# Differential attention in a hybrid layer: the scores of the new unit move between the two value passes in TensorE's order

## The chip, the cores and the metric

The kernel runs on the 8 cores of one Trainium2 chip, one batch element per core, with no exchange between them. The metric is the device time of one execution in microseconds, taken from the slowest core; the median of the runs counts.

## What is computed

One layer: RMSNorm of x, one input projection, three head groups, one output projection with the residual, and a final RMSNorm. The three groups are an mLSTM (chunkwise recurrence), differential causal attention, and cross-attention to a memory of 256 rows. The change touches the second group alone. Cut to it, the reference is:

```python
# D_MODEL 1024, SEQ 4096, 4 heads, q and k of width 64 in two maps, v of width 128
for j in range(S_ // Q_BLOCK):                     # 128-query blocks
    lo, hi = j * Q_BLOCK, (j + 1) * Q_BLOCK
    s = einsum('bhmqd,bhmkd->bhmqk', q[:, :, :, lo:hi], k[:, :, :, :hi]) * scale
    mask = arange(hi)[None, :] <= arange(lo, hi)[:, None]
    p = softmax(where(mask, s, -inf), axis=-1)
    pd = p[:, :, 0] - lam * p[:, :, 1]             # difference of the two maps
    outs.append(einsum('bhqk,bhkd->bhqd', pd, v[:, :, :hi]))
od = rmsnorm(concat(outs), dnorm_g) * (1 - lam_init)
y_d = od * silu(z_d)                               # q, k, v, z_d: columns of h @ w_in
```

## The kernel before

The program has three stages: the mLSTM with the first projections (to about 404 us of the profiled span), the differential attention (404 to 1140 us, function `diff_stage`), and the cross-attention with the output projection (the rest). Only `diff_stage` is changed.

**Units.** The attention is cut into 544 units `(h, sg, kp)`: head, segment of 256 queries, pair of 128-key tiles. A segment `sg` has the units `kp = 0..sg`; its last one, `kp == sg`, is the diagonal one and is masked. A unit `u` goes through four steps:

- `scores(u)`, TensorE, 4 matmuls (L1133) of 64 rows by 256 queries, two maps by two key tiles, into one half of four PSUM banks. Two halves alternate, so `scores(s)` waits on `d_exp` until the exponentials of unit `s-2` have been taken.
- the exponentials, ScalarE, one instruction (L1222) into one of four buffers `pt`.
- `values(u, False, ...)`, the first pass over the values, TensorE, 8 matmuls (L1147; 6 in a diagonal unit, which also waits for VectorE's mask, L1331). Each matmul takes 64 of the 128 keys in its rows: the upper half of the rows works for one map, the lower half for the other, side by side.
- `values(u, True, ...)`, the second pass, as many matmuls, with the maps exchanged between the halves. It adds into the same two PSUM banks (4 and 5), so TensorE waits on `d_ph` until the first pass of the same unit has landed. The stretch from the end of a unit's first pass to its second is called its **joint** below.

After the diagonal unit of a segment VectorE copies banks 4 and 5 to `osb` (`take_o`, L1261), and only then may the first pass of the next segment's unit `kp == 0` write there (`d_oev`). This is the **change of segment**; there are 64 segments.

**Pieces.** The projections of q, k, v and the gate for later segments are cut into pairs, and each pair into six pieces of 4 to 15 matmuls (L1080, L1083) that are put into six iterations in a row. The table `PAIR_AT` says which iteration `s` has a piece; 348 of the 544 have one, the last at 490. A pair's first piece waits until VectorE has emptied banks 6 and 7 of what stood there (L1236, L1241, L1245, L1249, L1303). Every second pair's end gives ScalarE a tanh (L1212). `TURN_AT` gives 32 iterations a transposition of a finished segment pair (L1169).

**The order.** Each engine works its own list in order. TensorE's list is written by one loop over `s`. In iteration `s` stand the scores of unit `s`, the second pass of unit `s-3`, the first pass of unit `s-2`, and a piece if there is one. A piece comes at the iteration's end, except at a change of segment (`early`: unit `s-2` has `kp == 0`), where it comes ahead of the first pass. Since matmuls wait in order, an instruction that waits holds everything behind it on TensorE. The loop goes on for some iterations after the last scores, and there the scores are simply missing.

Of the kernel before, what the change touches and what calls it, by code (L numbers as in the profile page):

```python
# [918 lines left out]
def diff_stage(nc, sbuf, sem, ps, psw, win_v, part, mask_bf, ident_bf, hT, ydT, cstt,  # L919
# [9 lines left out]
    NS = len(UNITS)  # L929
# [8 lines left out]
    s, free_at, npair, nturn = 0, 0, NPRO // 2, 0  # L938
# [41 lines left out]
    with ExitStack() as es, nc.Block() as block:  # L980
# [15 lines left out]
        def keys(h, t0, n):  # L996

            return shared[:, 2 * (h % 2) + t0 // 2048, 2048 + t0 % 2048:2048 + t0 % 2048 + n]

        def pair(s):  # L1000
            return psw[:, (s % 2) * 1024:(s % 2 + 1) * 1024].rearrange("p (m f) -> p m f", m=2)
# [46 lines left out]
        def _(pe):  # L1048
# [5 lines left out]
            def ready(kind, i):  # L1054
                pe.wait_ge(d_rfree[bank(kind, i)], nth(kind, i))
# [31 lines left out]
            def pair_piece(p, i):  # L1087

                a, b = 2 * p, 2 * p + 1
                swapped, c0, c1 = PIECES[i]  # L1090
                if i == 0:
                    h, blk, j = JOBS[a]
                    if blk == 0:
                        pe.wait_ge(d_w[h % 2][j], 16 * (h // 2 + 1))
                        pe.wait_ge(d_w[h % 2][j + 1], 16 * (h // 2 + 1))
                    for x in (a, b):
                        if nth("job", x) > 1:
                            pe.wait_ge(d_rfree[bank("job", x)], nth("job", x) - 1)
                if swapped and c0 == 0:
                    pe.wait_ge(d_jp, p - NPRO // 2 + 1)  # L1100
                for c in range(c0, c1):
                    if not swapped:
                        if JOBS[a][2] == 2:
                            half_product(b, 1, c, c == 0, False)
                            m = half_product(a, 0, c, c == 0, False)
                        else:
                            half_product(a, 0, c, c == 0, False)
                            m = half_product(b, 1, c, c == 0, False)
                    else:
                        mb = half_product(b, 0, c, False, c == 7)  # L1110
                        m = half_product(a, 1, c, False, c == 7)
                if not swapped and c1 == 8:
                    m.then_inc(d_jp, 1)
                if swapped and c1 == 8:
                    mb.then_inc(d_rot, 1)
                    m.then_inc(d_rot, 1)

            def scores(s):
                h, sg, kp = UNITS[s]
                n = 8 * h + sg // 2  # L1120
                if s >= 2:
                    pe.wait_ge(d_exp, s - 1)
                else:
                    for b in (2 * s, 2 * s + 1):
                        pe.wait_ge(d_rfree[b], PRO_BANKS[b])
                if s == START[n]:
                    for j in range(2):
                        ready("job", 4 * n + j)
                f = 256 * (sg % 2)
                for i in range(2):  # L1130
                    for m in range(2):
                        r = slice(64 * m, 64 * m + 64)
                        x = pe.matmul(pair(s)[:, m, 256 * i:256 * (i + 1)], lhsT=keys(h, (2 * kp + i) * 128, 128)[r, :],  # L1133
                                      rhs=qdb[n % NQ][r, f:f + 256], start=True, stop=True, skip_group_check=True)
                x.then_inc(d_qk, 1)

            def values(u, second, flip):

                h, sg, kp = UNITS[u]
                diag = kp == sg  # L1140
                for i, t in ((0, 0), (0, 1), (1, 0), (1, 1)):
                    if diag and (i, t) == (1, 0):
                        continue
                    for rows in range(2):
                        m = rows ^ flip
                        r = slice(64 * rows, 64 * rows + 64)
                        x = pe.matmul(ps[4 + m][:, 129 * t:129 * (t + 1)],  # L1147
                                      lhsT=ptb[u % NP][r, m, 256 * i + 128 * t:256 * i + 128 * (t + 1)],
                                      rhs=V1b[h % 2][r, 2 * kp + i, :], start=not second and kp == 0 and (i, t) == (0, 0),
                                      stop=second and diag and i == t, skip_group_check=True)  # L1150
                x.then_inc(d_pv if second else d_ph, 1)

            def values_ready(u):
                h, sg, kp = UNITS[u]
                n, q = 8 * h + sg // 2, 16 * h + sg
                if kp == sg:
                    pe.wait_ge(d_mask, NDIAG[u] + 1)
                else:
                    pe.wait_ge(d_exp, u + 1)
                if u == START[n]:  # L1160
                    ready("job", 4 * n + 2)
                if kp == 0 and q >= 1:
                    pe.wait_ge(d_oev, 2 * q)

            def turn(n):
                pe.wait_ge(d_on, 4 * n + 4)
                o = take("turn", n)[:].bitcast(BF16)
                for t in range(4):
                    x = pe.transpose(out=o[:, t * 128:(t + 1) * 128], in_=onb[n % 2][:, t, :], identity=ident_bf[:])  # L1169
                x.then_inc(d_rot, 1)  # L1170

            def cross_ahead():

                pe.wait_ge(d_exp, NS)
                for j, ahead in ((0, c_pq), (1, c_pz)):
                    pe.wait_ge(c_w[0][j], 16)
                    for c in range(8):
                        m = pe.matmul(ps[j][:], lhsT=cross_weights(shared, 0, j)[:, c, :], rhs=hT[:, c, 0:512],
                                      start=c == 0, stop=c == 7, skip_group_check=True)
                    m.then_inc(ahead, 1)  # L1180
# [2 lines left out]
                project(i)  # L1183
            pe.wait_ge(d_init, 1)
            for s in range(LASTIT):
                if s < NS:
                    scores(s)
                early = 2 <= s < NS + 2 and UNITS[s - 2][2] == 0
                if 3 <= s < NS + 3:
                    pe.wait_ge(d_ph, s - 2)  # L1190
                    values(s - 3, True, s % 2)
                if early and s in PAIR_AT:
                    pair_piece(*PAIR_AT[s])
                if 2 <= s < NS + 2:
                    values_ready(s - 2)
                    values(s - 2, False, s % 2)
                if s == LASTIT - 1:
                    cross_ahead()
                if s in TURN_AT:
                    turn(TURN_AT[s])  # L1200
                if not early and s in PAIR_AT:
                    pair_piece(*PAIR_AT[s])
# [505 lines left out]
```

## Time and profile before

| what | value |
|---|---|
| median of 3 runs | 1479.02 us (1478.11 to 1554.49) |
| profiled execution: its own time | 1480.65 us |
| profiled execution: span of the slowest core | 1479.1 us (cores 1462.2 to 1479.1) |
| attention stage in that span | 404 to 1140 us, 736 us |
| TensorE matmuls busy, whole span | 1301.6 us, 88% |
| ScalarE busy | 954.2 us, 65% |
| VectorE busy | 750.1 us, 51% |
| exponentials (L1222) | 544, 541.3 us busy, 1029 ns each |
| value matmuls (L1147) | 8448, 366.4 us busy, 221 ns each |
| score matmuls (L1133) | 2176, 225.4 us busy, 276 ns each |

A row of the timeline merges instructions of one kind that follow each other: its first number is the start in us, its second the time to the end of the last. Matmuls are pipelined, so the second number holds the way through the array of the last one, while the start of the next row tells when TensorE went on. Times are therefore read from start to start. `PEld` are the weight loads ahead of the matmuls.

### The profile page before, as it was taken

To read this page: it belongs to the slowest core of one execution; us is meant where nothing else is said; L and a number is where in the kernel's file an instruction comes from. 1 tells how busy PE (TensorE), PEld (TensorE's weight loads), DVE (VectorE), ACT (ScalarE), POOL (GpSimd) and SP (SyncE) were. 2 spreads that over 40 slices of the span, in tenths; PEclk is the share of its full clock that TensorE was granted. 3 is DMA by queue.
4 is the path that set the end of the run, shared out by engine and by line. 5 is a ranking of instruction groups with operands and counts; after the bars stand their busy time and mean duration, and the time that the engine had idled before them with its cause. 6 is when DMAs were issued, how large, how long until landed. Compare 5 with 4: busy or idle time off the path is not lost. (4 is left out here: it accounts for less than half of the span.)

```text
span 1479.1 us, 48745 instructions; the slowest of 8 cores (1462.2 to 1479.1 us)
## 1 busy us (share of the span) xinstructions
PE 1301.6 (88%) x18336; PEld 882.5 (60%) x18336; DVE 750.1 (51%) x2158; ACT 954.2 (65%) x1551; POOL 315.1 (21%) x464
## 2 busy tenths in 40 slices
PE   3899799988789998789987999979987999999997
PEld 2455355554467777577765778857775444444543
DVE  3644378898454332543325433264232756666664
ACT  3543488887267887578866778857796544445452
POOL 6642188888200000000010000010001100000000
PEclk9999899999899999899998999989999999999999
DMA  9961000041000003000030000030003714433323
GB/s 200 233 176 43 1 2 2 4 42 16 2 2 4 3 4 31 2 3 4 3 31 2 3 3 4 3 31 2 3 3 31 129 58 138 132 120 120 124 84 111
DMA packets 72625, 70.56 MB, mean 48 GB/s; under 512 B 30288, under 2 KB 64208, under 8 KB 72400
## 3 DMA queue, kind: packets, MB, share of 16 engines
q1 hardware_dynamic: 39120, 52.34, 11.2%
q0 software_dynamic: 33280, 15.10, 8.8%
q8 instruction: 156, 2.56, 0.7%
q14 instruction: 69, 0.57, 0.1%
HBM read 65.75 MB, written 16.78 MB: 56 GB/s over the span
## 5 line engine op out<-in xcount | busy, mean ns | idle before, releaser
L1222 ACT ACTIVATE pt<-psw 128x1024 bf16<-128x1024 f32 x544 | 541.3, 1029 | 179.8 <-PE psw L1133 167.9
L1147 PE MATMUL psw<-V,pt 64*128 64x129 bf16 x8448 | 366.4, 221 | 66.0 <-DVE osb L1261 62.0
L1147 PEld LDWEIGHTS psw<-V,pt 64*128 64x128 bf16 x8448 | 304.4, 96 | 114.2 <-issue 109.3
L1080 PE MATMUL psw<-hT,shared 64*128 64x512 bf16 x1392 | 263.1, 380 | 7.0 <-DVE qd L1241 3.4
L1133 PE MATMUL psw<-qd,shared 64*128 64x256 bf16 x2176 | 225.4, 276 | 16.5 <-issue 6.8
L1039 POOL TENSOR_TENSOR dsm<-dsm,dmhalf 128x4 f32<-128x4 f32 x32 | 32.3, 1009 | 711.0 <-DVE dsm L1288 711.0
L1133 PEld LDWEIGHTS psw<-qd,shared 64*128 64x128 bf16 x2176 | 111.8, 95 | 62.6 <-issue 30.6
L1083 PE MATMUL psw<-shared,hT 64*128 64x128 bf16 x1856 | 134.4, 219 | 0.0
L370 PE MATMUL psw<-hT,wm_bf 128*128 128x512 bf16 x512 | 124.3, 387 | 4.9 <-DMA wm_bf<-w_in 2.3
L1463 PE MATMUL psw<-hT,shared 128*128 128x512 bf16 x496 | 118.0, 382 | 0.0
L1083 PEld LDWEIGHTS psw<-shared,hT 64*128 64x128 bf16 x1856 | 112.1, 95 | 0.0
L1261 DVE COPY osb<-psw 128x258 f32<-128x258 f32 x128 | 48.5, 420 | 99.4 <-PE psw L1147 98.6
L1331 DVE TENSOR_TENSOR pt<-pt,mask_bf 128x512 bf16<-128x512 bf16 x64 | 27.2, 425 | 139.7 <-ACT pt L1222 139.7
L1080 PEld LDWEIGHTS psw<-hT,shared 64*128 64x128 bf16 x1392 | 82.5, 94 | 22.2 <-issue 10.1
L1425 POOL TENSOR_TENSOR ss<-ss,omhalf 128x1 f32<-128x1 f32 x32 | 17.8, 557 | 302.4 <-ACT ss L1571 302.4
L1560 ACT ACTIVATE th<-psw 128x512 f32<-128x512 f32 x32 | 19.1, 598 | 93.4 <-PE psw L1463 93.4
L370 PEld LDWEIGHTS psw<-hT,wm_bf 128*128 128x128 bf16 x512 | 47.2, 99 | 53.9 <-issue 10.0
L1463 PEld LDWEIGHTS psw<-hT,shared 128*128 128x128 bf16 x496 | 47.6, 99 | 52.2 <-issue 1.6
L1245 DVE CAST V<-psw 128x512 bf16<-128x512 f32 x32 | 22.1, 691 | 102.0 <-PE psw L1083 57.4
L1518 PE MATMUL psw<-shared,xmy 128*128 128x512 bf16 x256 | 65.7, 379 | 1.2 <-DVE yc L1617 1.2
L1518 PE MATMUL psw<-shared,ydT 128*128 128x512 bf16 x256 | 65.7, 379 | 0.0
L1518 PE MATMUL psw<-wo,yc 128*128 128x512 bf16 x256 | 65.7, 379 | 0.0
(212 smaller groups left out, 2102.3 us busy)
## 6 DMA issues: line engine op xcount, KB each, us to landing
hT<-x SPq DMA_DIRECT2D x32, 512.0 KB, 6.3
out<-hT SPq DMA_DIRECT2D x32, 512.0 KB, 3.3
shared<-w_in POOLq DMA_DIRECT2D x24, 256.0 KB, 6.6
kT<-x SPq DMA_DIRECT2D x9, 512.0 KB, 6.8
zs<-x SPq DMA_DIRECT2D x8, 512.0 KB, 6.2
scr<-x SPq DMA_DIRECT2D x8, 512.0 KB, 6.9
vc<-x SPq DMA_DIRECT2D x7, 512.0 KB, 6.9
shared<-w_kv POOLq DMA_DIRECT2D x8, 256.0 KB, 10.2
```

What stands on the lines that cost most here:

```text
L370: m = pe.matmul(o[:], lhsT=lhs(c), rhs=rhs(c), start=c == 0, stop=c == 7, skip_group_check=True)
L1039: pool.tensor_tensor(out=rstd(n), in0=rstd(n), in1=mhalf[:], op=ALU.pow).then_inc(d_pow, 1)
L1080: return pe.matmul(o[:], lhsT=wd[r, c, :], rhs=hT[r, c, b * 512:(b + 1) * 512], start=start, stop=stop, skip_group_check=True)
L1083: m = pe.matmul(o[:, tt * 128:(tt + 1) * 128], lhsT=hT[r, c, (4 * b + tt) * 128:(4 * b + tt + 1) * 128], rhs=wd[r, c, :], start=start and ...
L1133: x = pe.matmul(pair(s)[:, m, 256 * i:256 * (i + 1)], lhsT=keys(h, (2 * kp + i) * 128, 128)[r, :], rhs=qdb[n % NQ][r, f:f + 256], start=Tr ...
L1147: x = pe.matmul(ps[4 + m][:, 129 * t:129 * (t + 1)], lhsT=ptb[u % NP][r, m, 256 * i + 128 * t:256 * i + 128 * (t + 1)], rhs=V1b[h % 2][r, ...
L1222: act.activation(out=ptb[s % NP][:], in_=pair(s), func=AF.Exp).then_inc(d_exp, 1)
L1245: dve.tensor_copy(out=V1b[h % 2][:, 4 * b:4 * b + 4, 0:128], in_=o[:].rearrange("p (t d) -> p t d", d=128)).then_inc(free, 1)
L1261: dve.tensor_copy(out=osv[:, 2 * half:2 * half + 2, m, :], in_=ps[4 + m][:, 0:258].rearrange("p (t x) -> p t x", x=129)).then_inc(d_oev, 1)
L1331: dve.tensor_tensor(out=diag, in0=diag, in1=mask_bf[:].unsqueeze(1).unsqueeze(1).to_broadcast([128, 2, 2, 128]), op=ALU.mult).then_inc(d_m ...
L1463: m = pe.matmul(o[:], lhsT=cross_weights(shared, h, j)[:, c, :], rhs=hT[:, c, cols(n)], start=c == 0, stop=c == 7, skip_group_check=True)
L1518: m = pe.matmul(ps[4 + half][:], lhsT=lhs, rhs=wout(c)[:, half * 512:(half + 1) * 512], start=c == 0, stop=c == 11, skip_group_check=True)
```

## The change

In TensorE's loop the scores of unit `s` move behind the second pass of unit `s-3`. The instructions, their number and all waits stay; the lists of the other engines stay as they are.

```diff
             for s in range(LASTIT):
-                if s < NS:
-                    scores(s)
                 early = 2 <= s < NS + 2 and UNITS[s - 2][2] == 0
                 if 3 <= s < NS + 3:
                     pe.wait_ge(d_ph, s - 2)
                     values(s - 3, True, s % 2)
+                if s < NS:
+                    scores(s)
                 if early and s in PAIR_AT:
                     pair_piece(*PAIR_AT[s])
                 if 2 <= s < NS + 2:
                     values_ready(s - 2)
                     values(s - 2, False, s % 2)
```

TensorE's list at the change to segment 15 of head 1, before. `pt3` is the diagonal unit that ends segment 14, `pt0` the first unit of segment 15; the first pass of `pt0` waits for `d_oev`:

```order
L1133 MATMUL psw<-qd0,shared 128x256 [waits d_exp]
L1133 MATMUL psw<-qd0,shared 128x256 x3
L1147 MATMUL psw<-V1_1,pt3 128x129 [waits d_ph]
L1147 MATMUL psw<-V1_1,pt3 128x129 x5
L1080 MATMUL psw<-hT,shared 128x512 x4
L1147 MATMUL psw<-V1_1,pt0 128x129 [waits d_exp,d_oev]
L1147 MATMUL psw<-V1_1,pt0 128x129 x7
L1133 MATMUL psw<-qd0,shared 128x256 [waits d_exp]
L1133 MATMUL psw<-qd0,shared 128x256 x3
L1147 MATMUL psw<-V1_1,pt0 128x129 [waits d_ph]
L1147 MATMUL psw<-V1_1,pt0 128x129 x7
```

and the same place now:

```order
L1147 MATMUL psw<-V1_1,pt3 128x129 [waits d_ph]
L1147 MATMUL psw<-V1_1,pt3 128x129 x5
L1133 MATMUL psw<-qd0,shared 128x256 [waits d_exp]
L1133 MATMUL psw<-qd0,shared 128x256 x3
L1080 MATMUL psw<-hT,shared 128x512 x4
L1147 MATMUL psw<-V1_1,pt0 128x129 [waits d_exp,d_oev]
L1147 MATMUL psw<-V1_1,pt0 128x129 x7
L1147 MATMUL psw<-V1_1,pt0 128x129 [waits d_ph]
L1147 MATMUL psw<-V1_1,pt0 128x129 x7
L1133 MATMUL psw<-qd0,shared 128x256 [waits d_exp]
L1133 MATMUL psw<-qd0,shared 128x256 x3
```

The scores have moved from ahead of the last second pass of segment 14 into the stretch between it and the first pass of segment 15, and the next scores from inside `pt0`'s joint to behind it.

TensorE's list near the end of the attention, where there are no pieces, before:

```order
L1133 MATMUL psw<-qd1,shared 128x256 [waits d_exp]
L1133 MATMUL psw<-qd1,shared 128x256 x3
L1147 MATMUL psw<-V1_1,pt2 128x129 [waits d_ph]
L1147 MATMUL psw<-V1_1,pt2 128x129 x7
L1147 MATMUL psw<-V1_1,pt3 128x129 [waits d_exp]
L1147 MATMUL psw<-V1_1,pt3 128x129 x7
```

and now:

```order
L1147 MATMUL psw<-V1_1,pt2 128x129 [waits d_ph]
L1147 MATMUL psw<-V1_1,pt2 128x129 x7
L1133 MATMUL psw<-qd1,shared 128x256 [waits d_exp]
L1133 MATMUL psw<-qd1,shared 128x256 x3
L1147 MATMUL psw<-V1_1,pt3 128x129 [waits d_exp]
L1147 MATMUL psw<-V1_1,pt3 128x129 x7
```

Here too the scores have left the joint: the second pass of `pt2` now follows the first pass of `pt2`, which stood at the end of the iteration before.

## Rows read from the trace of the kernel before

**Rows 1.** Stretches: length, busy time by engine, granted clock; the attention stage.

```profile
core 5: us, PE busy (x) PEld busy (x) DVE busy (x) ACT busy (x) POOL busy (x), PEclk, DMA share, GB/s
404.00:1140.00 736.00, 644.84 (x14004) 530.39 (x14005) 280.39 (x966) 553.09 (x575) 45.42 (x47) 0.97 0.07 9
```

**Rows 2.** Waits in the stage, 404 to 1140 us: total, times, longest.

```profile
ACT pt L1222 <- PE psw L1133: 167.9, 287, 5.3
...
DVE osb L1261 <- PE psw L1147: 98.6, 45, 4.1
PE psw L1147 <- DVE osb L1261: 62.0, 63, 3.9
```

**Rows 3.** Timeline of TensorE at a change of segment; start, length, instructions, idle before.

```profile
762.76 0.38 PE L1133 MATMUL psw<-qd,shared 64*128 64x256 bf16 x4
762.98 0.33 PE L1147 MATMUL psw<-V,pt 64*128 64x129 bf16 x6
763.16 0.59 PE L1080 MATMUL psw<-hT,shared 64*128 64x512 bf16 x4
764.47 0.41 PE L1147 MATMUL psw<-V,pt 64*128 64x129 bf16 x8 [0.72 <-DVE osb L1261]
764.70 0.40 PE L1133 MATMUL psw<-qd,shared 64*128 64x256 bf16 x4
765.03 0.64 PE L1147 MATMUL psw<-V,pt 64*128 64x129 bf16 x16
```

**Rows 4.** Timeline of TensorE, starts of scores from one pair's end into the next.

```profile
768.57 0.40 PE L1133 MATMUL psw<-qd,shared 64*128 64x256 bf16 x4
...
769.25 0.40 PE L1133 MATMUL psw<-qd,shared 64*128 64x256 bf16 x4
...
770.29 0.40 PE L1133 MATMUL psw<-qd,shared 64*128 64x256 bf16 x4
...
771.63 0.27 PE L1133 MATMUL psw<-qd,shared 64*128 64x256 bf16 x2
```

**Rows 5.** Weight loads after the last scores: joints with nothing in them.

```profile
1136.20 0.49 PEld L1147 LDWEIGHTS psw<-V,pt 64*128 64x128 bf16 x16 [0.30 <-issue]
1136.98 0.26 PEld L1147 LDWEIGHTS psw<-V,pt 64*128 64x128 bf16 x8 [0.30 <-issue]
```

**Rows 6.** Timelines near the stage's end, no pieces: scores, and ScalarE's exponentials.

```profile
1133.39 0.39 PE L1133 MATMUL psw<-qd,shared 64*128 64x256 bf16 x4
...
1134.31 0.39 PE L1133 MATMUL psw<-qd,shared 64*128 64x256 bf16 x4
...
1124.89 12.02 ACT L1222 ACTIVATE pt<-psw 128x1024 bf16<-128x1024 f32 x13 [1.34 <-PE psw L1133]
```

**Rows 7.** Timeline of TensorE: a pair's first piece waits for its banks.

```profile
466.38 0.40 PE L1133 MATMUL psw<-qd,shared 64*128 64x256 bf16 x4
...
468.13 0.37 PE L1080 MATMUL psw<-hT,shared 64*128 64x512 bf16 x1 [0.78 <-DVE qd L1241]
...
468.77 0.38 PE L1133 MATMUL psw<-qd,shared 64*128 64x256 bf16 x3
```

**Rows 8.** Timeline of TensorE: scores after a tanh of ScalarE.

```profile
540.33 0.40 PE L1133 MATMUL psw<-qd,shared 64*128 64x256 bf16 x4
...
541.69 0.40 PE L1133 MATMUL psw<-qd,shared 64*128 64x256 bf16 x4 [0.39 <-ACT pt L1222]
```

**Rows 9.** Stretches after a long stop and at the stage's end (columns as rows 1).

```profile
796.00:802.00 6.00, 4.70 (x65) 4.03 (x67) 3.02 (x11) 2.05 (x2) 1.01 (x1) 0.50 0.01 3
1085.00:1138.00 53.00, 45.40 (x1044) 35.78 (x1040) 9.91 (x34) 47.93 (x52) 4.51 (x5) 1.00 0.22 23
```

**Rows 10.** Timeline of TensorE inside the first of these stretches.

```profile
797.30 0.62 PE L1147 MATMUL psw<-V,pt 64*128 64x129 bf16 x8 [3.90 <-DVE osb L1261]
...
798.39 0.61 PE L1133 MATMUL psw<-qd,shared 64*128 64x256 bf16 x4
...
799.66 0.64 PE L1133 MATMUL psw<-qd,shared 64*128 64x256 bf16 x4
```

## The prediction

> **What bounds the kernel now.** I read the stretches first, then the waits, then TensorE's timeline unit by unit. The attention stage is 736 us, half of the span; TensorE's matmuls are busy for 645 us of it and ScalarE for 553 [rows 1]. TensorE is the nearer bound, and the list of waits says the same: ScalarE stood 168 us in 287 waits for scores, while TensorE's largest wait is one of 62 us in 63 pieces, for the copies of the sums at a change of segment [rows 2]. So the question is what each unit costs on TensorE, from scores to scores.
>
> The starts give the parts. Scores hold TensorE 0.22 us (762.76 to 762.98) and a pass over the values 0.23 us (764.47 to 764.70) [rows 3]. A unit without a piece whose joint is filled takes 0.22 + 0.23 + 0.23 = 0.68 us (768.57 to 769.25); with a piece of six wide matmuls 1.34 us (770.29 to 771.63), so such a piece is worth 0.65 [rows 4]. The exponentials come one per 0.92 us when nothing holds them (13 in 12.02 us), and where there are no pieces the scores go at that pace, 1133.39 to 1134.31 [rows 6]. The stage thus swings between two bounds: TensorE where pieces stand, ScalarE where none do.
>
> **What a joint costs.** After the last scores the trace has joints with nothing in them. From one second pass to the next there are 0.78 us, with 0.46 us of passes inside; an empty joint costs 0.32 us [rows 5]. Now the scores lie in every joint. Where a piece or a transposition lies there too, the wait is hidden with or without them. Where only the scores do, 0.11 us show: after the first pass at 764.47 the scores start at 764.70 and end their issue at 764.92, but the second pass starts at 765.03 [rows 3]. The change takes the scores out. A filled joint stays filled. A joint with scores alone, which I call bare, costs 0.32 instead of 0.11, and TensorE needs 0.32 + 3 parts = 1.00 us for such a unit instead of 0.79. That is +0.21 us, if TensorE was what the unit waited for.
>
> How many are bare follows from the tables of pieces and turns. Of the 541 joints that have scores today, 331 have a late piece or a turn in front of the second pass, and 210 are bare. I sorted the units by the starts of their scores in the timeline; the sums below are of those start differences.
>
> **Term 1, the gain.** At a change of segment the first pass waits for the copies, and these for the last second pass. Today that pass stands behind the scores; with the change it starts 0.22 us earlier and the scores run in the shadow of the copies. The shadow is long enough: between the last second pass's issue end (763.16) and the next first pass (764.47) there are 1.31 us, of which scores and the short piece would fill 0.65 [rows 3]. This holds for the 49 changes of segment with a filled joint. VectorE itself waited for TensorE in 45 of its copies [rows 2]; in the others it was late by its own work. 45 x 0.22 gives **-9.9 us**; the bounds are 0 and -10.8.
>
> **Term 2.** The joint just behind a change of segment is always bare, unless there is a turn, because the piece stands ahead of the first pass there. In 34 such and like units a running pair's piece follows. TensorE is the bound there, since ScalarE has just run dry. 34 x 0.21 gives **+7.1 us**.
>
> **Term 3.** 79 units with a bare joint have no piece. 44 of them lie behind the last piece. They sum to 77.2 us now, 0.98 each: most go at ScalarE's 0.92 [rows 6], and ten take 1.30 to 1.57, as the one at 540.33, whose successor waits until 541.69 for an exponential that a tanh held up [rows 8]. With the change TensorE needs 1.00 for each and no longer outruns ScalarE, so those waits go into the joint: 79.0 us, **+1.8 us**. Bounds: 79 x 0.08 = 6.3 if the tanh waits stay, 0 below.
>
> **Term 4.** 57 units with a bare joint start a pair. They would need 1.00 + 0.65 = 1.65 us. 34 of them take less today, 1.39 on the mean (the plain one 1.34 [rows 4]), and lose 0.26 each, 8.8 us. The other 23 wait for their banks anyway, as the unit of 466.38 to 468.77, whose piece came 0.78 us late [rows 7]; a later TensorE waits less there. **+8.8 us**, between 0 and 57 x 0.31 = 17.7.
>
> **Term 5.** 25 units with a bare joint have a turn; most are held by an exponential now, for some tenths. Between 0 and 25 x 0.21 = 5.3 I take **+2 us**. The last 14 bare joints stand at a change of segment; there the second pass keeps its place and only the scores move into the shadow: 0. Sum of the bare joints: 34 + 79 + 57 + 25 + 14 = 209, and one at the edge.
>
> **The clock.** After TensorE had stood 3.90 us for a copy, the next 6 us ran at a granted clock of 0.50, the lower level of 1.2 GHz, while the last 53 us of the stage, where it stops a little in every unit, ran at 1.00, that is 2.4 GHz [rows 9, 10]. By the rows the change, which makes such short stops longer by 0.1 us, costs nothing here. The Trainium skill (TensorE: Matmul & The Clock Gate, section "A second HAM failure mode: psum-queue depth-cycling") speaks against it: frequent short idling of TensorE between groups of matmuls can make its clock swing between the levels and cost throughput. The trace does not agree so far; by that rule the time would be the third rival's.
>
> **The sum.** -9.9 + 7.1 + 1.8 + 8.8 + 2 = +9.8 us. The profiled execution took 1480.65 us, 1.6 above the median; from the median of 1479.0 the change leads to **1489 us**, 0.7% more. No DMA, no other engine's list and no count of instructions changes.
>
> **The rivals.**
>
> *The joints are free.* TensorE stands somewhere in most units anyway, for exponentials or banks, so the longer joints only move waiting about, and the gain of term 1 stays alone: 1479 - 10 = **1469 us**. For it speak the 23 first pieces with waits and the tanh waits [rows 7, 8]; against it that behind a change of segment nothing else holds TensorE, and that 0.92 is below 1.00. It decides if the unit near the end still takes 0.92.
>
> *Every joint is paid in full, slower than before.* The waits that I let absorb terms 3 to 5 hang on TensorE's own earlier work: an exponential on the scores, a bank on the pair before. If they move along with it, the 196 bare joints away from changes of segment cost 0.21 each, 41 us, less 10: 1479 + 31 = **1510 us**, 2.1% slower. For it: ScalarE's waits are nearly all for scores [rows 2], and these come later in the iteration. Against it: today's waits for exponentials need TensorE to run ahead at 0.68 or 0.79, and at 1.00 it doesn't. It passes 2% from 0.20 us per joint.
>
> *The clock falls.* At 0.50 a unit with a filled joint takes 1.27 us (798.39 to 799.66) instead of 0.68 [rows 4, 10], 1.87 times as long. If the 44 units behind the last piece fell to that level, each would cost 0.87 more, 38 us: **1527 us**. For it stands that TensorE works less densely there than before; against it that the clock stays at 1.00 with the present stops [rows 9].
>
> **How the numbers follow.** I give the sum above 0.70, the free joints 0.11, full payment 0.12, the clock 0.05, and 0.02 to what I haven't seen. The first case alone spans 1480 to 1500 by the bounds of its terms taken together. To leave out no more than 0.2, the range takes in full payment: **1477 to 1511 us**. About 2%, or 30 us, is what a measurement of this kernel can tell from no change. Faster by more needs a gain three times the largest that I find: 0.01. Slower by more needs the clock, or full payment at its upper half, with part of what is unseen: 0.12. Within 2%: 0.87.
>
> **What the new profile would show.** Term 1: TensorE's wait for copies shrinks from 62 us to about 50, and the first pass follows the second pass of the change by the same 1.5 us as now, with the scores between. Terms 2 to 4: weight loads of second passes with an idle of 0.30 us ahead in some 200 places; scores 1.00 us apart behind the last piece, not 0.92; the exponentials there no longer in unbroken runs. Term 4: fewer and shorter waits of first pieces for banks. The clock at 0.50 only after stops of several us, as now. I am wrong if units near the end still go at 0.92, if units with pieces take other than 1.34, or if the copies come no earlier after the diagonal unit.

## The result and the profile after

| what | before | after |
|---|---|---|
| median in the same session | 1483.0 us | 1507.4 us |
| ratio, 95% interval | | 1.016 [1.010, 1.022] |
| the same, repeated in another session | 1483.4 us | 1509.9 us; 1.018 [1.014, 1.021] |
| profiled execution: own time, span | 1480.65, 1479.1 us | 1504.70, 1503.2 us |
| first to last first pass of the attention, mean of 8 cores | 719.9 us | 746.1 us |

Some executions of any of these kernels run several per cent longer, with the cores of one die at a lower clock; the ratios, and the clock figures taken over many runs, leave them out. The change makes the kernel about 24 us slower, where +10 was forecast; the time lies inside the range, towards full payment. All of it falls in the attention stage (+26.2 us).

The stretches of the new kernel: the stage, a place of 3.4 us that comes up below, and the end of the stage (columns as in [rows 1]).

```profile
core 3: us, PE busy (x) PEld busy (x) DVE busy (x) ACT busy (x) POOL busy (x), PEclk, DMA share, GB/s
404.00:1163.00 759.00, 657.27 (x14003) 542.81 (x14002) 280.73 (x963) 562.09 (x575) 45.43 (x47) 0.96 0.07 8
1083.20:1086.60 3.40, 3.25 (x38) 2.19 (x39) 0.00 (x0) 1.02 (x1) 0.00 (x0) 0.50 0.02 5
1110.00:1161.00 51.00, 41.29 (x936) 32.71 (x936) 8.68 (x31) 47.07 (x47) 4.51 (x5) 1.00 0.23 23
```

Against [rows 1] the stage is 23 us longer at the same work, and at 0.96 instead of 0.97; its end keeps 1.00 on this core, as [rows 9] had it.

The waits of the stage (total us, times, longest).

```profile
ACT pt L1222 <- PE psw L1133: 187.3, 289, 5.4
...
PEld psw L1147 <- issue: 157.2, 336, 5.4
DVE osb L1261 <- PE psw L1147: 87.5, 45, 3.5
...
PE psw L1147 <- DVE osb L1261: 49.4, 56, 3.9
```

TensorE's wait for the copies fell from 62.0 [rows 2] to 49.4 us, where about 50 was forecast. ScalarE waits 19 us more for scores. The weight loads of value passes, which stood 109.3 us in 199 places before, stand 157.2 us in 336: for the most part the longer joints.

TensorE's timeline of the new kernel at four places: a pair's first piece, a change of segment, a place late in the stage, and the stretch without pieces.

```profile
524.90 0.41 PE L1147 MATMUL psw<-V,pt 64*128 64x129 bf16 x8
525.13 0.40 PE L1133 MATMUL psw<-qd,shared 64*128 64x256 bf16 x4
525.34 0.41 PE L1147 MATMUL psw<-V,pt 64*128 64x129 bf16 x8
525.70 0.82 PE L1080 MATMUL psw<-hT,shared 64*128 64x512 bf16 x6
526.35 0.41 PE L1147 MATMUL psw<-V,pt 64*128 64x129 bf16 x8
...
774.54 0.35 PE L1147 MATMUL psw<-V,pt 64*128 64x129 bf16 x6
774.72 0.39 PE L1133 MATMUL psw<-qd,shared 64*128 64x256 bf16 x4
774.93 0.61 PE L1080 MATMUL psw<-hT,shared 64*128 64x512 bf16 x4
776.04 0.96 PE L1147 MATMUL psw<-V,pt 64*128 64x129 bf16 x16 [0.50 <-DVE osb L1261]
776.82 0.40 PE L1133 MATMUL psw<-qd,shared 64*128 64x256 bf16 x4
...
1083.17 1.38 PE L1147 MATMUL psw<-V,pt 64*128 64x129 bf16 x16 [1.19 <-DVE osb L1261]
1084.32 0.66 PE L1133 MATMUL psw<-qd,shared 64*128 64x256 bf16 x4
1084.75 0.67 PE L1147 MATMUL psw<-V,pt 64*128 64x129 bf16 x8
1085.18 1.51 PE L1080 MATMUL psw<-hT,shared 64*128 64x512 bf16 x6
...
1154.14 0.40 PE L1133 MATMUL psw<-qd,shared 64*128 64x256 bf16 x4
1154.36 0.96 PE L1147 MATMUL psw<-V,pt 64*128 64x129 bf16 x16
1155.14 0.40 PE L1133 MATMUL psw<-qd,shared 64*128 64x256 bf16 x4
```

The change of segment is as forecast: the scores stand between the last second pass and the wait, and the first pass follows 1.50 us behind that pass (774.54 to 776.04; 762.98 to 764.47 in [rows 3]). Behind it the price shows: the next scores start 0.78 us after the first pass instead of 0.23, since an empty joint and the second pass now stand ahead of them. The last rows are a unit without a piece: 1.00 us from scores to scores, 0.92 in [rows 6].

The weight loads there show the empty joint, which stood only behind the last scores before [rows 5], and ScalarE's exponentials show the pace.

```profile
1153.88 0.26 PEld L1147 LDWEIGHTS psw<-V,pt 64*128 64x128 bf16 x8 [0.30 <-issue]
...
1154.88 0.26 PEld L1147 LDWEIGHTS psw<-V,pt 64*128 64x128 bf16 x8 [0.30 <-issue]
```

```profile
1147.56 11.16 ACT L1222 ACTIVATE pt<-psw 128x1024 bf16<-128x1024 f32 x11 [0.80 <-PE psw L1133]
```

That is 1.01 us for each of 11 exponentials; 13 took 12.02 us, 0.92 each, in [rows 6].

**Term by term.** I cut TensorE's list, in both kernels alike, at the last matmul ahead of each joint. A unit then holds its joint, the second pass, the scores, the first pass, and its own piece or turn, and a wait counts for the unit whose instruction waits. The sums are the mean of the eight cores. The clock records tell how much of each sum lay at the lower level. As work there goes at half the pace (a piece that held TensorE 0.64 us takes 1.28, as shown further below), at most half of that time is lost; the fourth column gives how much that bound grew from before to after.

| part | forecast | measured | of it the clock, at most | measured in the repetition |
|---|---|---|---|---|
| 1: 49 changes of segment with a filled joint | -9.9 | -8.4 | +1.0 | -8.5 |
| 2: 34 bare joints with a running pair's piece | +7.1 | +8.8 | +1.8 | +8.4 |
| 3: 79 without a piece | +1.8 | +12.7 | +0.8 | +13.0 |
| 4: 34 first pieces whose unit took under 1.65 us | +8.8 | +4.1 | +2.7 | +3.9 |
| 4: 23 other first pieces | 0 | +3.8 | +2.0 | +4.1 |
| 5: 25 with a turn | +2 | +6.0 | -0.2 | +10.5 |
| 14 bare changes of segment | 0 | +0.1 | +0.5 | +1.1 |
| all other units | 0 | -0.7 | -0.2 | +0.4 |
| sum (before rounding) | +9.8 | +26.2 | +8.3 | +32.8 |

The forecast summed from scores to scores, which counts a wait for an exponential for the unit ahead of the scores that wait. Terms 3 and the 34 units of term 4 often follow each other, so for these two only the sum can be set against the forecast: 16.8 against 10.6.

In two units of term 5, 118 and 254, TensorE stops in every kernel and on every core, for 0.4 to 7.0 us, and the profile names nothing that it waits for. They hold 2.8 us of the term's 6.0, and 7.0 of its 10.5 in the repetition. Their rows, two from before and two from after, and the stretches around the first stop in each (columns as in [rows 1]; core 5 before, core 3 after):

```profile
564.08 1.05 PE L1147 MATMUL psw<-V,pt 64*128 64x129 bf16 x16 [2.89 <-issue]
...
755.91 0.40 PE L1133 MATMUL psw<-qd,shared 64*128 64x256 bf16 x2 [5.71 <-issue]
```

```profile
572.37 0.40 PE L1147 MATMUL psw<-V,pt 64*128 64x129 bf16 x4 [5.24 <-issue]
...
767.93 0.51 PE L1147 MATMUL psw<-V,pt 64*128 64x129 bf16 x6 [5.08 <-issue]
```

```profile
560.00:566.00 6.00, 3.11 (x56) 2.32 (x52) 1.60 (x3) 2.93 (x4) 0.00 (x0) 0.79 1.12 98
```

```profile
566.00:574.00 8.00, 2.62 (x44) 1.95 (x38) 1.38 (x2) 2.57 (x4) 0.00 (x0) 0.83 1.01 93
```

The core's DMA engines have a busy share of 1.12 and 1.01 there, where it is 0.07 over the stage. Whether the transfers cause the stops wasn't tried. Taken together over the two units, the mean of the cores is 7.7 us before, 7.4 to 9.1 in six of the trial kernels, and 10.5 to 14.7 in the three traces that have the new order away from the changes of segment everywhere.

So of the 16 us by which the sum was missed, up to 8.3 are the clock and 2.8 stand in these two units. The rest, at least 5, are waits that were to absorb a longer joint and didn't.

### The profile page after: what moved, and what is told of

The parts are those of the page before. It is cut to its first block and busy times, and to the rows that moved or that the text cites. A ratio compares the mean times of both kernels' runs of the same rounds, so it can differ in the third digit from the quotient of the medians.

```text
span 1503.2 us, 48745 instructions; the slowest of 8 cores (1489.6 to 1503.2 us)
## 1 busy us (share of the span) xinstructions
PE 1313.6 (87%) x18336; PEld 894.7 (60%) x18336; DVE 751.2 (50%) x2158; ACT 961.6 (64%) x1551; POOL 315.0 (21%) x464
## 5 line engine op out<-in xcount | busy, mean ns | idle before, releaser
L1222 ACT ACTIVATE pt<-psw 128x1024 bf16<-128x1024 f32 x544 | 550.5, 1025 | 194.0 <-PE psw L1133 187.3
L1147 PE MATMUL psw<-V,pt 64*128 64x129 bf16 x8448 | 454.7, 222 | 93.2 <-DVE osb L1261 49.4
L1147 PEld LDWEIGHTS psw<-V,pt 64*128 64x128 bf16 x8448 | 350.4, 96 | 184.6 <-issue 157.2
L1133 PEld LDWEIGHTS psw<-qd,shared 64*128 64x128 bf16 x2176 | 96.3, 95 | 5.0 <-issue 3.8
```

The source lines that it names most:

```text
L1147: x = pe.matmul(ps[4 + m][:, 129 * t:129 * (t + 1)], lhsT=ptb[u % NP][r, m, 256 * i + 128 * t:256 * i + 128 * (t + 1)], rhs=V1b[h % 2][r, ...
L1222: act.activation(out=ptb[s % NP][:], in_=pair(s), func=AF.Exp).then_inc(d_exp, 1)
```

## The experiments

All kernels but the repetition choose the place of the scores for each iteration: where `between` holds they stand in the new place, elsewhere in the old one. The line with `between` is what differs:

```diff
-                if s < NS:
-                    scores(s)
                 early = 2 <= s < NS + 2 and UNITS[s - 2][2] == 0
+                between = early
+                if s < NS and not between:
+                    scores(s)
                 if 3 <= s < NS + 3:
                     pe.wait_ge(d_ph, s - 2)
                     values(s - 3, True, s % 2)
+                if s < NS and between:
+                    scores(s)
```

The code behind it stands three lines lower, so the exponentials are L1225, the copies L1264 and the mask L1334 there.

**The new place at changes of segment alone.** `between = early`, 63 iterations.

> The new order only in the iterations at a change of segment, the old order in all others. Here the scores leave the stretch ahead of the last second pass and run beside the copies, and the joint that follows keeps its own scores. Theory A (the gain of the first term is real and stands alone): 49 changes of segment by about 0.2 us, that is 9 to 10 us faster than before, a ratio of 0.993 to 0.994. Rival B (VectorE's copies are late by other work, or the later scores cost as much as the earlier pass gains): a ratio of 1.000, within 3 us. On the clock: if the stop at the change of segment lets the clock fall, the time at the lower level in the attention stage is that of the changed kernel, about 55 us per core; if the longer joints do it, it is that of before, about 39.

Measured: 0.999 [0.996, 1.002]; in the profiled execution the stage is 4.7 us shorter, not 9.9. The 41 changes behind a piece gained 7.2 us together, and part of it was handed back in short segments; the last experiment takes that up. The time at the lower clock in the stage is 43.8 us a core, between the two values that were to tell the stop from the joints.

**The new place everywhere else.** `between = not early`.

> The reverse: the new order in every iteration but those at a change of segment. All joints that had scores alone are now empty, and the gain is not there. Theory A (the terms of the prediction, with waits for exponentials and banks absorbing part): 7 + 2 + 9 + 2 = 20 us slower than before, a ratio of 1.013. Theory B (each empty joint is paid in full, as the trace of the changed kernel says): 35 us slower, a ratio of 1.023. On the clock: if longer joints let it fall, 50 us or more per core at the lower level in the stage.

Measured: 1.023 [1.020, 1.026], +34 us, close to the 35 of full payment. But the time at the lower clock grew here as well, from 38.8 to 55.8 us a core, worth up to 8.5 us, and units 118 and 254 are 3.3 us longer. The number alone therefore doesn't show that every joint is paid; it excludes that most of the bare joints are free.

**The new place at the 331 filled joints**, which the prediction held to be neutral away from changes of segment.

```diff
+                between = (s - 1 in TURN_AT or (s - 1 in PAIR_AT
+                           and not (2 <= s - 1 < NS + 2 and UNITS[s - 3][2] == 0)))
```

> The new order only where a late piece or a transposition already stands in the joint (331 iterations, 49 of them at a change of segment); the old order where the joint has scores alone. Theory A (a filled joint doesn't care, only the changes of segment gain): 9 us faster than before, as with the changes of segment alone, within 3 us of it. Rival B (scores that come 0.23 us later in the units with pieces starve ScalarE): 282 such units by up to 0.1 us, so up to 28 us less good than with the changes of segment alone, that is about 1.013.

Measured: 1.006 [1.003, 1.008], 9 us slower where 9 were to be gained. The gain is there: the 41 intervals that end at a change of segment behind a piece fell from 104.4 to 96.5 us. But where new order meets old, units got longer: the 49 intervals with a bare joint ahead of a first piece from 47.4 to 52.9 us, the 93 plain bare ones from 85.8 to 89.8, 1.4 of it in unit 118. (These are intervals from first pass to first pass.) TensorE's waits of before and of this kernel:

```profile
PE psw L1133 <- ACT pt L1222: 4.4, 10, 0.6
```

```profile
PE psw L1147 <- DVE osb L1264: 54.9, 56, 4.5
PE psw L1133 <- ACT pt L1225: 9.2, 21, 0.8
```

Scores that start 0.23 us later behind a filled joint start their exponentials later, and the next scores in the old place find them unfinished: 21 such waits, 10 before, 4.8 us more. The stage of the profiled execution is 6.2 us longer, of which the clock can account for up to 3.7. So this path by way of ScalarE is seen, but not all of the 9 us is shown to be its price.

**The new place at the 57 first pieces of term 4.** Here and below `filled` is short for the condition of the last experiment.

```diff
+                between = s in PAIR_AT and PAIR_AT[s][1] == 0 and not early and not filled
```

> The new order only in the 57 iterations in which a pair's first piece stands and the joint has scores alone: the fourth term by itself. Theory A (the prediction: waits for banks and exponentials absorb): 9 us slower than before, a ratio of 1.006. Theory B (these waits move along with TensorE, each joint is paid in full): 57 x 0.30 = 17 us slower, 1.0115. Rival C (only the joint itself counts, the old wait for an exponential stays): 57 x 0.21 = 12 us, 1.008.

Measured: 1.008 [1.005, 1.012], 12 us by the medians (7 to 17), with 7.3 us of it in the stage of the profiled execution. Forecast (1.006) and full payment (1.0115) both lie inside the interval, and 57 x 0.21 = 12 in the middle, so the number doesn't choose. In the trace the 34 units cost 3.2 us and the 23 others 1.7, half of it the clock at most: the time at the lower level in the stage rose from 38.8 to 47.3 us a core.

**The new place at the 49 changes of segment with a filled joint**, term 1 alone: `between = early and filled`.

> The new order only at the 49 changes of segment whose joint is filled; the old order everywhere else, at the other 15 changes too. With all changes of segment in the new order the trace showed 7.2 us won at the 41 of these changes that follow a piece, and 2.9 us lost at the 14 whose joint has scores alone, with a time within 0.3% of before. Theory A (the loss belongs to those 14): 7 to 8 us faster than before, a ratio of 0.995. Rival B (the gain at the change is handed back later in the segment, when ScalarE is waited for): a ratio of 0.998 to 1.001.

Measured: 0.998 [0.996, 1.000]. That is less than the 10 us of term 1, as with all 63. The eight changes into segments 1 and 3, which are bare and keep the old order here, are 3.2 us longer as in the first experiment (3.1). So it isn't the new order at these changes that hands the gain back.

**The new place at the 79 joints of term 3.**

```diff
+                between = s not in PAIR_AT and s not in TURN_AT and not early and not filled
```

> The new order only in the 79 iterations with scores alone in the joint and no piece or transposition of their own: the third term by itself, 44 of them behind the last piece. Theory A (the prediction: there ScalarE sets the pace, TensorE goes from 0.98 to 1.00 us a unit): 2 to 3 us slower than before, a ratio of 1.002; scores 1.00 us apart behind the last piece. Theory B (each joint is paid in full): 79 x 0.21 = 17 us, 1.011.

Measured: 1.007 [1.005, 1.010], 11 us. In the trace the stage is 12.2 us longer: 6.3 in the 51 units behind the last pair and 5.9 elsewhere. TensorE's timeline behind the last piece:

```profile
1130.52 0.51 PE L1147 MATMUL psw<-V,pt 64*128 64x129 bf16 x6 [3.92 <-issue]
...
1131.57 0.66 PE L1133 MATMUL psw<-qd,shared 64*128 64x256 bf16 x4
...
1133.19 0.66 PE L1133 MATMUL psw<-qd,shared 64*128 64x256 bf16 x4
...
1134.82 0.66 PE L1133 MATMUL psw<-qd,shared 64*128 64x256 bf16 x4
...
1140.38 0.39 PE L1133 MATMUL psw<-qd,shared 64*128 64x256 bf16 x4
...
1141.38 0.40 PE L1133 MATMUL psw<-qd,shared 64*128 64x256 bf16 x4
```

Units go at 1.00 us, as the term had it; but after a stop of 3.92 us, for which the profile names nothing to wait for, they went at 1.62, the clock at its lower level. Elsewhere the term's 35 joints cost 7.5 us, 0.21 each and thus in full, and the 34 first pieces of term 4 gave back 2.6: their scores waited 6.0 us for exponentials in sum, 9.2 before. All 79 joints cost 13.2 us here and 12.7 in the full change: nearly the same alone as in company.

**The change repeated**, for a second measurement and a second trace.

> The changed kernel once more, beside the other two, to narrow its ratio: 1.013 to 1.019 if the first measurement holds. Its time at the lower clock in the attention stage: about 55 us per core if the longer joints let the clock fall, about 39, as before the change, if the first profile was an accident.

Measured: 1.018 [1.014, 1.021]; the stage is 752.7 us long, and 61.0 us of it lie at the lower clock (55.5 in the first trace).

**The new place at changes of segment from segment 4 on.** In the first experiment's trace the changes into segments 4 and up behind a piece gained 0.22 us each (34 of them; the expectation counts 36), and most of those into segments 1 to 3 lost, the eight into 1 and 3 together 3.1. VectorE's timeline at such short segments of the second head, in the first experiment's kernel, and under it with the old order there, in this experiment's:

```profile
782.04 0.76 DVE L1264 COPY osb<-psw 128x258 f32<-128x258 f32 x2 [0.96 <-PE psw L1147]
783.43 0.43 DVE L1334 TENSOR_TENSOR pt<-pt,mask_bf 128x512 bf16<-128x512 bf16 x1 [0.63 <-ACT pt L1225]
...
785.85 0.76 DVE L1264 COPY osb<-psw 128x258 f32<-128x258 f32 x2 [0.17 <-DVE odb L1280]
```

```profile
779.84 0.76 DVE L1264 COPY osb<-psw 128x258 f32<-128x258 f32 x2 [1.18 <-PE psw L1147]
780.84 0.42 DVE L1334 TENSOR_TENSOR pt<-pt,mask_bf 128x512 bf16<-128x512 bf16 x1 [0.24 <-ACT pt L1225]
...
783.26 0.76 DVE L1264 COPY osb<-psw 128x258 f32<-128x258 f32 x2 [0.17 <-DVE odb L1280]
```

From one copy to the next are 3.81 us with the new order and 3.42 with the old. The difference is VectorE's wait for the diagonal unit's exponentials ahead of the mask, 0.63 against 0.24: in so short a segment the moved scores stand at the next diagonal unit or beside it, and the next copies stand behind its mask in VectorE's list. So:

```diff
+                between = early and UNITS[s - 2][1] >= 4
```

> The new order only at changes into segments 4 to 15, the old order everywhere else. In the traces of the two earlier kernels with the new order at changes of segment, each change into a segment of 4 and up that follows a piece came 0.22 us earlier and kept it, those that follow a transposition or a joint with scores alone came no earlier, and the changes into segments 1 to 3 came up to 0.78 us later, 4.5 to 5 us in all. Theory A (this loss is that of the short segments, where the mask waits for the later exponential and the copies stand behind the mask in VectorE's list): 36 x 0.22 = 8 us faster than before, a ratio of 0.994 to 0.996, and the copies of segments 1 to 3 as before. Rival B (what is won at the changes is handed back elsewhere): 0.998 to 1.000.

Measured: **0.994 [0.992, 0.996]**, 1476.2 us against 1486.2 on the same chip. The stage is 6.2 us shorter, and the time at the lower clock in it 40.1 us, about that of before. The 34 changes gain 7.5 us, and the eight into segments 1 and 3 lose 0.2 instead of 3.1, which bears out the reading of VectorE's rows. This version is the only one whose interval lies wholly on the faster side of the kernel before.

## Why the prediction was right in part

- **Right: the direction, and term 1.** The copies' wait shrank as forecast (62.0 to 49.4 us). The 34 changes behind a piece into segments from 4 on gain 0.22 us each, the 7 into shorter ones 0.4 together. The 8 behind a turn gain nothing: in the trace of before VectorE goes into these copies without a pause, late by its own work. The forecast had counted four changes out for that.
- **Right: term 2, the bare changes of segment, and the two prices.** The 0.32 us of an empty joint and the 1.00 us of a unit without a piece stand in the trace. The forecast of rows 0.30 idle in some 200 places fits the 137 more weight-load waits only roughly.
- **Wrong: "those waits go into the joint" (term 3).** Counted from scores to scores, the 79 units took 0.98 us. Cut at the joints they took 0.86, because waits for exponentials belong to the scores behind them, often those of a first piece: the scores of the 34 shorter units of term 4 waited 9.2 us in sum. The 35 units that lie ahead of the last piece took 0.79 us, so nothing was there to absorb a longer joint; now they take 1.00. Behind the last piece it is 1.02 instead of 0.90. The waits themselves did shrink, but in term 4: its 34 shorter units went from 1.57 to 1.69 us and cost 4.1 instead of 8.8. Together the two terms cost 6.2 us more than forecast, up to 3.5 of their 16.8 us the clock.
- **Wrong: "a later TensorE waits less there" (term 4).** The 23 first pieces that were to cost nothing cost 3.8 us, 2.0 of it the clock at most. Their waits for banks fell from 10.4 to 8.1 us, while their joints grew by 23 x 0.21 = 4.8. In the kernel with the new order at first pieces alone they fell to 6.8. This fits waits that hang on the pair before, which TensorE also finishes later, and that move along in part.
- **Wrong: the absorption in term 5.** The 25 units cost 6.0 us where 2 were put. 2.8 of it stand in the two units with a long stop, which no term had. The 23 others cost 3.1 us although their clock was better than before; without the clock's bound it is 4.2 of 23 x 0.21 = 4.8, so nearly every joint beside a turn is paid.
- **Wrong: "costs nothing here", of the clock.** Time at the lower level, which I work out as twice the missing share of the granted clock, rose in the stage from 38.8 to 55.5 us a core, up to 8.3 us of time. (By the prediction's own rows a bare joint grows by 0.21 us, from 0.11 to 0.32, and not by the 0.1 that it names there.) The third rival had put the fall at the stage's end, and there it came on three of the eight cores only, for 3.4 us each, 1.3 us of the mean. About 6 us came at places such as the one at 1083, where the stop ahead is as long as before (1.19 us), about 5 at and behind the two long stops, and 4 among the short segments, where the level was often the lower one before too. At the places like 1083, the same units ran at full pace before:

```profile
1064.90 0.41 PE L1147 MATMUL psw<-V,pt 64*128 64x129 bf16 x8 [1.18 <-DVE osb L1261]
1065.13 0.40 PE L1133 MATMUL psw<-qd,shared 64*128 64x256 bf16 x4
...
1065.99 0.82 PE L1080 MATMUL psw<-hT,shared 64*128 64x512 bf16 x6
1066.63 0.40 PE L1133 MATMUL psw<-qd,shared 64*128 64x256 bf16 x4
```

  The piece held TensorE 0.64 us then (1065.99 to 1066.63), and takes 1.28 now (1085.18 to the second pass at 1086.46), at the granted 0.50 of the stretch shown above. The Trainium skill (TensorE: Matmul & The Clock Gate, section "A second HAM failure mode: psum-queue depth-cycling") says that frequent short idling between groups of matmuls can make the clock swing; the traces agree with it in the stage as a whole (38.8 to 55.5 us), and hardly at its end, where 51 us with such idling stayed at 1.00 on the core shown.
- **The rivals.** Free joints are excluded. The 195 joints of terms 2 to 5 cost 35.3 us, 0.18 each, against 0.10 forecast and 0.21 in full; without the clock's bound and the two stops they cost 26.3, 0.13 each. The second rival's mechanism thus holds in part, and the clock's rival in part, at another place. Its price was too high as well: with the clock at its lower level a unit behind the last piece took 1.62 us, not 1.87.
- **Open:** how much of the 8.3 us the clock really costs, and what brings it down. Over the whole program, as a mean over the runs of each kernel, the time at the lower level is 80 to 82 us a core in the kernel before, 95 and 99 with the change, and 96 with the new order away from the changes. But it is also 88 in the two kernels in which no bare joint became empty (the filled joints, and the changes with a filled joint), 95 with the 57 joints at first pieces alone, and only 84 with the 79 of term 3. So the number of longer joints alone doesn't set it. Open too is what stops TensorE in units 118 and 254. No kernel was tried that holds the clock while the joints get longer.

## What to carry to other kernels

A wait that is to absorb a delay has first to be followed back. Count it for the instruction that waits, not for the one before it: else a unit seems to have slack that stands in its neighbour. And where it hangs on the delayed engine's own earlier work, as the waits for banks do here, it moves along in part, and the delay is better put at its full price. When an instruction that fills a wait is moved to another wait, move it only where the new place is worth more: here the change pays at changes of long segments (0.994), and costs 2.3% at all places but the changes. And ask what the moved instruction feeds: scores that start 0.23 us later, in joints that stay filled, went with a kernel 9 us slower, and TensorE's waits for ScalarE rose from 4.4 to 9.2 us.

## What was not expected of the hardware

With the change, 43% more time lay at the lower clock in the stage (38.8 to 55.5, in the repetition 61.0 us a core), while a stretch of 51 us on the core shown, with an idle of 0.30 in nearly every unit, stayed at 1.00. And at two places TensorE stops for up to 7 us, with nothing named that it waits for, while the core's DMA engines are busy (1.01 and 1.12 in the stretches shown). These stops differ from core to core, and their mean was longest in the traces with most of the scores in the new place (10.5 to 14.7 us for the two together, 7.7 before).
